# A four-layer transformer kernel in split float32: retention's products moved ahead of the heads' factors, the gates' first banks set, and the second feed-forward's rows of x turned by four places

## What was changed

It has four parts. In retention, VectorE takes the factor of head h-3 after the scores of head h, where it took that of head h-2; the factors of heads 2 and 3 are now taken in the gate stage, ahead of the gates' second and third tile (before: head 3 alone, ahead of the second tile). The ring of six banks is set so that the gates' first product takes bank 0. For the second feed-forward ("ffn1") the row k of x lies in place (k + 4) % 8 of xs, both where it is written and where its up-products read it. Where the projection before a feed-forward has fewer than eight rows (bout has K = 4, and reads places 0 to 3), the first four rows no longer wait for its reads.

```diff
--- before.py
+++ after.py
@@ -371,6 +371,10 @@
             k = COL[name][0] + i
             return cf[p0:p1, k:k + 1]
 
+        def slot(nm, k):
+
+            return (k + 4) % 8 if nm == "ffn1" else k
+
         def rb(nm):
 
             if nm in ("qa", "kva"):
@@ -537,6 +541,9 @@
             def xhalf(k, i):
                 return xs[:, k, i, :]
 
+            def xhalf_turned(k, i):
+                return xs[:, (k + 4) % 8, i, :]
+
             def attention(pre, units, spec):
 
                 P, PT = spec["P"], spec["PT"]
@@ -656,7 +663,7 @@
                 plain = key in ("f2", "f3")
                 for h in range(2):
                     up, dn = ST[f"{key}.up{h}"], ST[f"{key}.dn{h}"]
-                    project(up, xhalf, lambda k: s_xlo[nm, k], lambda m: s_ev[up.key, m], hooks if h == 0 else {})
+                    project(up, xhalf_turned if nm == "ffn1" else xhalf, lambda k: s_xlo[nm, k], lambda m: s_ev[up.key, m], hooks if h == 0 else {})
                     project(dn, lambda k, i: act[:, k, i, :], lambda k: s_alo[up.key, k], lambda m: s_x[dn.key, m])
 
             ffn("f0", "ffn0", {13: [xstat("ffn0")]})
@@ -872,6 +879,7 @@
                     O_weighted(h - 1)
                 if h > 1:
                     ostat(h - 2)()
+            aim("main", 0)
             project(ST["og0"], xhalf, lambda k: s_xlo["m2_1", k], lambda m: s_ev["og0", m],
                     {14: [ostat(3)]})
             project(ST["oo0"], lambda k, i: O_go[:, k, i, :], lambda k: s_alo["og0", k], lambda m: s_x["oo0", m])
@@ -925,8 +933,9 @@
 
             def xlo(nm, k, gain):
                 q.wait_ge(*s_xhi[nm, k])
-                e.scalar_tensor_tensor(out=xs[:, k, 1, :], in0=x[:, k, :], scalar=col(gain, k),
-                                       in1=xs[:, k, 0, :].bitcast(F32), op0=ALU.mult,
+                s = slot(nm, k)
+                e.scalar_tensor_tensor(out=xs[:, s, 1, :], in0=x[:, k, :], scalar=col(gain, k),
+                                       in1=xs[:, s, 0, :].bitcast(F32), op0=ALU.mult,
                                        op1=ALU.subtract).then_inc(*s_xlo((nm, k)))
 
             def add_square(nm, k):
@@ -1578,8 +1587,8 @@
                             q.wait_ge(*s_pv["O", h - 2, kb])
                         e.tensor_tensor(O_at[jn % 8][:, 0:n], bank("osc", h, kb)[:, 0:n], O_D[:, h, 0:n],
                                         ALU.mult).then_inc(*s_prob(("O", h, kb)))
-                if h > 1:
-                    ofactors(h - 2)
+                if h > 2:
+                    ofactors(h - 3)
 
             def og(n):
                 s = ST[f"og{n}"]
@@ -1590,8 +1599,8 @@
                     h, b, k = f // 4, f % 4, f % 8
                     o = O_qk[:, [2 * h, 2 * h + 1, 8 + 2 * h, 9 + 2 * h][b], :]
                     t = O_u[f % 4]
-                    if f == 1:
-                        ofactors(3)
+                    if f in (1, 2):
+                        ofactors(f + 1)
                     q.wait_ge(*s_mm[s.key, m])
                     if f >= 4:
                         q.wait_ge(*s_alo[ST["og0"].key if f < 12 else "og1", (f - 4) % 8])
@@ -1650,7 +1659,7 @@
                 q.wait_ge(*ready)
                 if unread:
                     q.wait_ge(*unread)
-                e.activation(xs[:, k, 0, :], x[:, k, :], ACT.Copy, scale=col(gain, k)).then_inc(*s_xhi((nm, k)))
+                e.activation(xs[:, slot(nm, k), 0, :], x[:, k, :], ACT.Copy, scale=col(gain, k)).then_inc(*s_xhi((nm, k)))
 
             def turn_of(nm, k):
 
@@ -1721,7 +1730,7 @@
                     hi(c + 3)
                     if i - half in (0, 1):
                         for m in (2 * (i - half), 2 * (i - half) + 1):
-                            xhi(nm, m, nm, s_x[s.key, m], s_mm[s.key, "k", m])
+                            xhi(nm, m, nm, s_x[s.key, m], s_mm[s.key, "k", m] if s.K == 8 else None)
                             xsquare(nm, m, s_x[s.key, m])
                 for m in range(4, 8):
                     xhi(nm, m, nm, s_x[s.key, m], s_mm[s.key, "k", s.K - 1])
```

## The program it belongs to

```python
# second layer of the first block, after the dilated attention
x = x + o.reshape(B, S, B_OUT_WIDTH) @ b_w_out[bl]            # K = 512, stage "bout"
h = rms_norm(x, ffn_norm_g[layer])                            # norm "ffn1"
x = x + conv_ffn(h, ffn_w_up, ffn_conv_w, ffn_conv_b, ffn_w_down)

# fourth layer (odd_mixer): RET_HEADS = 4, RET_QK = 256, RET_V = 512
z = h @ w_in
q, k = rope(z[..., :nq]), rope(z[..., nq:2 * nq])
v, g = z[..., 2 * nq:2 * nq + nv], z[..., 2 * nq + nv:]
o = rmsnorm(retention(q, k, v), out_norm)                     # retention: decayed causal q k^T times v
o = o.reshape(B, S, nv) * jax.nn.silu(g)
x = x + o @ w_out
```

## The kernel as it stood

| | |
|---|---|
| time, median of 3 runs | 2645.1 us (2643.66 to 2645.62) |
| the profiled execution | 2642.6 us, span 2640.8 us |
| TensorE (PE) busy | 2618.8 us (99% of the span) |
| its weight loads (PEld) | 2134.8 us (81%) |
| VectorE (DVE) busy | 1371.1 us (52%) |
| ScalarE (ACT) busy | 969.4 us (37%) |
| GpSimd (POOL) busy | 114.9 us (4%) |
| chain that ended last | PE 95%, DVE 2%, ACT 2%, issue 1% |
| all of PE's idle time | span less busy, about 22 us |

### Its profile

The page is one execution under the profiler, slowest core; times in us unless marked ns, Lnnn a source line. Parts: engine busy times, 40 slices in busy tenths (PEclk is TensorE's granted clock), DMA queues, the critical chain, the costliest instruction groups (busy, mean ns, idle before and its releaser), DMA issues.

```text
span 2640.8 us, 31123 instructions
## 1 busy us (share of the span) xinstructions
PE 2618.8 (99%) x12530; PEld 2134.8 (81%) x12530; DVE 1371.1 (52%) x2142; ACT 969.4 (37%) x1529; POOL 114.9 (4%) x124
## 2 busy tenths in 40 slices
PE   9999999999999999999999999999999999999999
PEld 7867888888889888888876788888888688888887
DVE  4365773664435776376658544345452365544343
ACT  4274442443226643244445432223222233422221
POOL 0000000000000100000012000000110500000000
PEclk9999999999999999999999999999999999999999
DMA  4311223232231133223220223232332032223232
GB/s 157 129 57 64 85 91 104 96 108 100 96 98 62 41 104 110 82 96 104 94 88 28 79 97 104 94 98 89 103 120 88 8 103 97 96 96 104 90 98 84
DMA packets 66767, 240.51 MB, mean 91 GB/s; under 512 B 7664, under 2 KB 7792, under 8 KB 66496
## 3 DMA queue, kind: packets, MB, share of 16 engines
q1 hardware_dynamic: 63936, 229.38, 26.5%
q0 software_dynamic: 2688, 9.14, 1.1%
HBM read 236.36 MB, written 2.13 MB: 90 GB/s over the span
## 4 chain that ended last, share of the span: by engine, by line
PE 95%; DVE 2%; ACT 2%; issue 1%; DMA 0%; POOL 0%; SPq 0%; DVEq 0%; ACTq 0%; POOLq 0%
PE ps L447 29%; PE ps L449 29%; PE ps L448 29%; PE ps L556 2%; PE ps L858 1%; PE ps L576 1%; PE ps L596 1%; PE ps L845 1%; ACT m_B_P L1744 0%; PE ps L710 0%; ACT m_E_P L1744 0%; PE ps L562 0%; PE ps L512 0%; DMA m_x<-in_xT 0%; DVE m_E_P L1017 0%
## 5 line engine op out<-in xcount | busy, mean ns | idle before, releaser
L447 PE MATMUL ps<-m_xs,m_wsp 128*128 128x512 f32 x2232 | 873.0, 391 | 4.6 <-DVE m_xs L928 3.8
L449 PE MATMUL ps<-m_xs,m_wsp 128*128 128x512 f32 x2232 | 868.5, 389 | 0.0
L448 PE MATMUL ps<-m_xs,m_wsp 128*128 128x512 f32 x2232 | 868.4, 389 | 0.0
L1635 ACT ACTIVATE m_wsp<-m_raw 128x1024 fp32r<-128x1024 f32 (+1 forms) x429 | 446.1, 1051 | 777.2 <-PE ps L449 747.5
L902 DVE TENSOR_TENSOR m_wsp<-m_raw,m_wsp 128x1024 fp32r<-128x1024 f32 (+1 forms) x429 | 517.3, 1222 | 165.7 <-ACT m_wsp L1635 165.3
L447 PEld LDWEIGHTS ps<-m_xs,m_wsp 128*128 128x128 f32 x2232 | 418.9, 188 | 94.5 <-issue 8.8
L449 PEld LDWEIGHTS ps<-m_xs,m_wsp 128*128 128x128 f32 x2232 | 418.9, 188 | 87.7
L448 PEld LDWEIGHTS ps<-m_xs,m_wsp 128*128 128x128 f32 x2232 | 419.0, 188 | 87.5 <-issue 1.4
L954 DVE TENSOR_TENSOR m_x<-m_x,ps 128x512 f32<-128x512 f32 x104 | 71.1, 688 | 316.7 <-PE ps L449 316.7
L447 PE MATMUL ps<-m_wsp,m_xs 128*128 128x512 f32 x320 | 125.8, 393 | 0.0
L449 PE MATMUL ps<-m_wsp,m_xs 128*128 128x512 f32 x320 | 125.1, 391 | 0.0
(11 more groups left out here) (301 smaller groups left out, 3203.4 us busy)
## 6 DMA issues: line engine op xcount, KB each, us to landing
m_raw<-in_w SPq DMA_DIRECT2D x427, 512.0 KB, 3.3
m_A_cb<-csum POOLq DMA_DIRECT2D x16, 256.0 KB, 3.8
m_x<-in_xT SPq DMA_DIRECT2D x4, 512.0 KB, 7.7
m_B_bias<-in_biasB POOLq DMA_DIRECT2D x8, 256.0 KB, 3.2
out<-m_x SPq DMA_DIRECT2D x8, 256.0 KB, 2.0
m_raw<-in_w SPq DMA_DIRECT2D x4, 256.0 KB, 6.9
m_O_D<-in_decay POOLq DMA_DIRECT2D x1, 1024.0 KB, 5.3
m_O_cs<-in_ropeo POOLq DMA_DIRECT2D x1, 512.0 KB, 3.6
```

Source lines behind the costliest of these rows:

```text
L447: e.matmul(out, lh, rh, start=first, stop=False)
L448: e.matmul(out, lh, rl, start=False, stop=False)
L449: return e.matmul(out, ll, rh, start=False, stop=final)
L1635: e.activation(wsp[n % NSP][:, 0, o:1024], raw[n % NRAW][:, o:1024], ACT.Copy).then_inc(*s_hi(n))
```

## Forecast, written ahead of the run

The prediction took TensorE, busy 99% of the span, to bound the kernel. Its terms, 4.67 + 0.75 + 0.9 - 0.3 = 6.0 us gained, gave 2639.1 us, range 2637.4 to 2641.4.

## Timing with the edit

New time over old: 0.9979, so close to no change.

The changed kernel takes 2638.0 us (median of 7 runs, 2636.07 to 2641.33) against 2645.4 us for the kernel before (median of 7 runs too): the ratio is 0.9979, 95% interval 0.9970 to 0.9988. By the ratio that is 5.6 us less, between 3.2 and 7.9 us; the two medians differ by 7.4 us, which lies in that interval. The prediction was 2639.1 us, in 2637.4 to 2641.4 us.

The account below looks back on a forecast made before the run.

Parts of the forecast that it names:

- The main cause: Retention, last head: moving the reciprocal behind the products removes idle time and slow clock together, 4.67 us gained.
- The second feed-forward: Second feed-forward: VectorE's sums end some 2 us sooner, TensorE's 0.77 us wait goes; about 0.9 us gained with restart.
- The gates' first bank: Gates' first product: its 0.76 us wait for a bank ScalarE still empties goes, as bank 0 is free; 0.75 us gained.
- The loss at GpSimd: Third sum of squares: GpSimd ends hardly earlier than the gates ask for it; 0.3 us lost.
- The rival that did not come: Gate stage: two reciprocals of 3.35 us delay VectorE's low parts and TensorE; 2.6 us loss, 2647.7 us; slower 0.03.

## Review

### Why the prediction was right, and which terms were off

**The main cause.** The kernel got faster because VectorE's reciprocal of a head's factor (3.35 us, one 128x512 row) no longer stands in its program ahead of the last head's decay products. There it kept TensorE without a free score bank for 2.79 us. TensorE began again at 2079.24 us at full clock; from 2079.69 to 2083.10 us the granted clock was 0.50, the level of 1.2 GHz. Windows of the kernel before:

```profile
2079.24:2079.69 0.45, 0.45 (x2) 0.42 (x3) 0.41 (x1) 0.00 (x0) 0.31 (x2) 1.00 0.00 0
2079.69:2083.10 3.41, 3.41 (x10) 2.26 (x9) 0.72 (x2) 0.00 (x0) 2.15 (x2) 0.50 0.00 0
2083.10:2084.00 0.90, 0.90 (x3) 0.38 (x2) 0.00 (x0) 0.00 (x0) 0.00 (x0) 1.00 0.00 0
```

The stretch from the last head's scores to the next sum of squares fell from 17.68 us to 13.00 us. With only the factors' order put back it took 17.69 us and the kernel 2643.6 us, ratio 0.9994 to the kernel before; with only the factors' order changed it took 13.00 us and the kernel 2639.1 us, ratio 0.9979, the ratio of the whole change. The intervals of these ratios are over 4 us wide, so what the other parts are worth is read from the traces and not from the times.

**The way of sizing that step.** The prediction took the cost from two stretches with the same work, one with the stall and one without (17.68 - 13.01 = 4.67 us), instead of from the wait of 2.79 us alone. Measured: 4.68 us. The wait alone would have missed 1.9 us: 3.41 us at half the clock cost 1.7 us, and about 0.2 us are the restart. That those 1.9 us follow from the idle time was only assumed. With the reciprocal in front of the last head's products cut to 256 of its 512 columns, 1.60 us less idle time made the stretch 3.28 us shorter, and the clock stayed at 1.00. The page "TensorE: Matmul & The Clock Gate" of the Trainium skill, section "What's actually happening", says that the throttled state is the default and that activity releases it, with 1.2 and 2.4 GHz as the only levels. The trace agrees on the two levels, and the clock was back at 1.00 after steady work.

The traces do not tie the fall to one length of gap. In the attention of the third layer, which the change does not touch, TensorE waits 1.63 us for ScalarE in both kernels; the windows over it have a clock of 0.79 in the kernel before and 1.00 in the changed one:

```profile
1425.00:1433.00 8.00, 6.37 (x34) 3.92 (x33) 5.63 (x31) 6.76 (x21) 0.00 (x0) 0.79 0.01 2
```

```profile
1425.00:1433.00 8.00, 6.37 (x45) 4.54 (x44) 7.07 (x37) 7.02 (x23) 0.00 (x0) 1.00 0.01 2
```

So a gap of 1.19 us that was not followed by the low clock, once, does not make such gaps safe. What is shown for retention is this: both profiled kernels with the gap of 2.79 us had the low clock behind it, and the four with 1.19 us or no gap had not. The mean granted clock of all executions points the same way: 0.9972 and 0.9967 for the kernel before and the one with the factors put back (17 and 10 executions), 0.9981 and 0.9984 for the changed kernel and the one with only the factors moved (7 and 8). One fall of this length is worth 0.0006.

**The second feed-forward.** Predicted was a wait of 0.77 us gone, 0.9 us with the restart. Measured: 1.14 us (24.49 to 23.35 us), in every run with the rows turned, and none in those without. The reason given was right: the first rows' factors are no longer held back by the projection's reads, so VectorE's two sums and four residuals are done sooner. VectorE's residuals start at 913.97 us against 916.25 us, although this execution was 1.1 us behind by then: 3.4 us sooner, where the prediction put some 2 us. As TensorE waited only 0.77 us there, either was enough. By TensorE's second product after the old wait 1.01 us are gained, wait and restart together, and 1.14 us by the norm's sum; the prediction's 0.9 us was a little small.

**The gates' first bank: the term was too large.** Predicted were 0.75 us for a bank that is free at once. Beside the factors it is worth 0.21 us (11.15 to 10.94 us). In the trace before, TensorE waited 0.76 us for that bank; once TensorE waits 0.7 us for GpSimd just before, ScalarE empties most of it in that time: with only the factors moved the gates' first product starts 1.05 us after the third sum of squares, against 1.86 us before and 0.54 us with bank 0 taken as well. With the factors in their old place the bank gave 0.60 us beside the turned rows: the first product started 1.33 us sooner, the second 1.00 us sooner, and at the fourth sum of squares TensorE then came up against GpSimd, which left 0.60 us.

**The loss at GpSimd: too small a term, and the reason was incomplete.** Predicted were 0.3 us, because GpSimd's sum ends hardly before TensorE asks for it. Measured were 0.69 us of wait, 0.78 us in the stretch. The margin was small, as said; but what used it up was VectorE. Before, the third head's factor stood ahead of the gate stage, VectorE waited 6.23 us for it, and its first low part of the weights began at 2106.69 us. Now that factor comes later, and the low part begins at 2092.23 us, beside GpSimd's last square of the third head: the square took 1.83 us instead of 1.04 us, the low part 1.91 us instead of 1.22 us. The prediction had looked at what the moved reciprocals hold up, and not at what starts sooner without them. With that low part held back until GpSimd was through, the square took 1.04 us and the wait was gone. The page "GPSIMD Engine Reference" of the Trainium skill, section "1. Specifications", says that GpSimd shares its SBUF interfaces with VectorE and that an instruction of VectorE with two SBUF inputs contends with it. The trace agrees: the low part reads two SBUF tiles and slowed the square; a reciprocal, which reads one, ran beside the same kind of square and left it at 1.04 us.

**The sum.** The terms off cancel: 0.75 - 0.3 = 0.45 us was predicted for bank and GpSimd, 0.98 - 0.78 = 0.20 us was measured, of which most of the 0.98 came with the factors; the feed-forward gave 0.24 us more than predicted. Predicted 6.0 us, measured over the stretches 6.0 us, and 5.6 us (3.2 to 7.9) by the ratio. The main term was right for its reason. That the others add up so well, with one too small at the feed-forward and two off at the gates, is luck.

**The rival that did not come.** The prediction's strongest way to a loss was that the two reciprocals moved into the gate stage hold up VectorE's low parts of the weights, and so TensorE. They stand there now:

```profile
2108.63 3.34 DVE L955 RECIPROCAL m_O_rb<-m_O_rb 128x512 f32<-128x512 f32 x1
2116.42 3.35 DVE L955 RECIPROCAL m_O_rb<-m_O_rb 128x512 f32<-128x512 f32 x1
```

TensorE's waits from the last head's scores through the gates hold one line, and it is not theirs (timeline 2040 to 2130 us):

```profile
engine line waited for: us in total, times, longest us
PE ps L516 <- POOL m_O_h L2207: 0.7, 1, 0.7
```

A gate tile takes TensorE about 5.4 us (24 matmuls, 0.227 us apart), and VectorE about 4.5 us without a reciprocal. With one it falls about 2.4 us behind, twice, and the program puts the low parts two chunks, about 10.9 us, ahead. So the backlog is absorbed, but with little to spare. The tightest chunk after the reciprocals has its low part done at 2124.30 us, and TensorE takes it up 1.28 us later:

```profile
2123.08 1.22 DVE L910 TENSOR_TENSOR m_wsp<-m_raw,m_wsp 128x1024 fp32r<-128x1024 f32 x1
...
2125.58 0.39 PE L451 MATMUL ps<-m_xs,m_wsp 128*128 128x512 f32 x1
```

In the kernel before the least room in this stage was 1.87 us. With VectorE's first low part held back for GpSimd it was 0.41 us, so that cure of the wait for GpSimd takes nearly all the room that is left.

### What to carry to other kernels

Size a stall by two stretches with the same work, one that has it and one that hasn't; the wait in the list of waits leaves out the slow clock behind it, here 1.9 us on top of 2.8 us. On an engine that runs in order, what another engine waits for goes ahead of what is needed only later, and the later place has to be checked for room, here 1.28 us at its tightest. Ask also what the engine will start sooner once the work is moved, and what that runs beside. Gains of two changes on one chain do not add: a wait removed at one place lets another take its room, so undo or do each part alone before calling it worth its wait.

### What was not expected of the hardware

VectorE's subtraction with two SBUF inputs and GpSimd's square slow each other: 1.22 us became 1.91 us and 1.04 us became 1.83 us when they ran side by side, and both were back at 1.23 and 1.04 us when VectorE began after GpSimd. In the kernel before the two met as well, at 2106.69 us (1.97 and 1.84 us), where TensorE did not wait for it; the change moved that meeting to a place where it did.

TensorE's clock did not fall in the idle time of 2.79 us but 0.45 us after it, with TensorE at work again (0.32 us after it in the kernel with only the factors' order put back). An idle time of 2.79 us was followed by the lower level in both kernels that had it, and one of 1.19 us was not; but the same wait of 1.63 us was followed by it in one kernel's execution and not in the other's, and in two of the six traces the clock fell once with no idle time ahead of it.
